# Second mixer of a two-block layer: gate tile of heads 0, 1 behind their value tile, output product woven with the heads, all low parts on VectorE

## Chip, core and metric

One core of one Trainium2 chip. The metric is the device time of one execution in microseconds (us). The kernel before has a median of 1039.7 us over three runs (1038.41 to 1040.13).

## What is computed

Two transformer blocks over 256 tokens of width 1024, in float32. The first block has attention, a gated linear attention and an MLP; the second has an mLSTM mixer, an MLP and a gated embedding. The change touches the second block's mixer and the start of both MLPs:

```python
def mlstm_mixer(xn, w_in, b_gates, head_norm, w_out):
    u = xn @ w_in
    q, k, v, o, g = jnp.split(u, [QK_WIDTH, 2 * QK_WIDTH, 2 * QK_WIDTH + V_WIDTH,
                                  2 * QK_WIDTH + 2 * V_WIDTH], axis=-1)
    ...
    h_fwd = mlstm_scan(q, k, v, g[0], g[1])
    h_bwd = flip(mlstm_scan(flip(q), flip(k), flip(v), flip(g[2]), flip(g[3])))
    h = (h_fwd + h_bwd).transpose(0, 2, 1, 3)
    h = h * lax.rsqrt(jnp.mean(jnp.square(h), axis=-1, keepdims=True) + EPS)
    h = h * head_norm.astype(jnp.float32).reshape(MLSTM_HEADS, MLSTM_DV)
    h = h.reshape(B, S, V_WIDTH) * jax.nn.sigmoid(o.astype(jnp.float32))
    return h.astype(xn.dtype) @ w_out

h = h + mix
h = h + sqrelu_mlp(rmsnorm(h, norm_mlp[i]), mlp_w1[i], mlp_w2[i])
```

There are four heads; head h has 256 of the 1024 columns of `v`, `o` and `w_out`'s rows.

## The kernel before

**Splitting.** Every matrix product is made of three float32r products: low part of the activations by high part of the weights, high by high, high by low (`product`, L583). Weights come in tiles of 1024 x 512, each as four units of 128 x 1024 (512 KB) through a ring of four slots `raw` (SyncE issues the DMA of a unit when the unit four places earlier has been cut, L537 to L541). ScalarE writes the high part of a unit (`split_unit`, L1056, recorded at L1054: a **round**), and then VectorE subtracts it from the unit to get the low part (L1413, recorded at L1411: a **cut**). For the tiles named in `POOL_CUTS` (`mv0`, `mv1`, `mo0`, `mo1`, `wmo0`) GpSimd makes the cut instead (L560). There are two buffers for cut tiles, by the tile's place in the list `SPLIT`, so the round of a tile waits until the product of the tile two places earlier has ended (`wait_used`, L513).

**Order.** All engines walk through one list of steps (`PLAN1`, MLP a, `PLAN2`, MLP b, `PLAN3`), each taking what is its own of a step, in that order; semaphores join them. `PLAN2`, the second mixer, is made by `mixer2_plan` (L248). A step `("mm", tile, g, q)` is piece q of group g of a tile: a group is 128 tokens (or 128-row feature groups) by 512 columns in one PSUM bank of 0 to 3, four pieces a group, and a piece is two row chunks of 128, so six matmuls with 512 moving columns. `Plan.tile` (L160) issues whole groups and puts the other engines' steps behind them; `Plan.woven` (L130) puts the next tile's rounds and cuts, and a list of side steps, between single pieces. Before, the second mixer uses `tile` alone.

**Heads.** Each head passes through four parts (`m_head`): `a`, TensorE broadcasts the running maximum and makes the scores (L957, L960), VectorE subtracts (L1861) and ScalarE takes exp (L1313); `b`, VectorE masks and scales (L1867, L1871); `c`, TensorE makes numerator and denominator (L972, L978); `d`, VectorE divides (L1877 to L1890). Then comes the **merge** in five parts (`merge`): 1, ScalarE sums squares (L1235) and takes Ln and Exp (L1132, L1133: the guess of 1/sqrt) while VectorE scales the sum (L1453); 2, VectorE refines the guess (L1460 to L1463) and multiplies by norm and by the sigmoid of the gate (L1750), which posts `head_ready`; 3, TensorE transposes the head (L846), waiting for `head_ready`; 4, VectorE multiplies by the gain (L1758) and ScalarE makes the high part (L1054); 5, VectorE makes the low part (L1411), which posts `head_lo`. The gate tiles are `mo0` (heads 0, 1) and `mo1` (heads 2, 3); ScalarE takes their sigmoid at L1386. The output product `wmo0`, `wmo1` waits at its chunk pairs for the `head_lo` of heads 0 to 3 in turn (L629).

**Start of an MLP.** `turn` brings the residual into feature-major form in four quarters: TensorE transposes (L689), VectorE multiplies by the gain (L1504; in MLP a also adds a shift, L1507), ScalarE and VectorE make high and low part. Quarters 0, 1 hold chunks 0 to 3 of the 1024 features, quarters 2, 3 chunks 4 to 7. The first product, tile `au0` or `bu0` (`up`, L850), takes its four column blocks one after the other, each over chunks 0 to 7. In MLP b the norm's factor is applied later, so its sums (ScalarE L1123, L1132, L1133, VectorE L1472 and on) come behind the turn, and the rounds and cuts of tile `bu1` behind these sums.

## Time and profile before

| | before |
|---|---|
| median of three runs | 1039.7 us |
| the profiled execution | 1040.79 us |
| its span | 1039.0 us |
| TensorE (matmul) busy | 950.5 us, 91% |
| VectorE busy | 608.9 us, 59% |
| ScalarE busy | 481.6 us, 46% |
| GpSimd busy | 57.4 us, 6% |
| mean granted TensorE clock | 0.953 |

Times inside the profile are microseconds from the start of the span. The second mixer runs from about 657 to 801 us, MLP b from there. "Granted clock" is 1.00 at 2.4 GHz and 0.50 at 1.2 GHz.

### The profile page before, as it was taken

To read this page: it belongs to the slowest core of one execution; us is meant where nothing else is said; L and a number is where in the kernel's file an instruction comes from. 1 tells how busy PE (TensorE), PEld (TensorE's weight loads), DVE (VectorE), ACT (ScalarE), POOL (GpSimd) and SP (SyncE) were. 2 spreads that over 40 slices of the span, in tenths; PEclk is the share of its full clock that TensorE was granted. 3 is DMA by queue.
4 is the path that set the end of the run, shared out by engine and by line. 5 is a ranking of instruction groups with operands and counts; after the bars stand their busy time and mean duration, and the time that the engine had idled before them with its cause. 6 is when DMAs were issued, how large, how long until landed. Compare 5 with 4: busy or idle time off the path is not lost.

```text
span 1039.0 us, 14903 instructions
## 1 busy us (share of the span) xinstructions
PE 950.5 (91%) x5540; PEld 812.5 (78%) x5540; DVE 608.9 (59%) x939; ACT 481.6 (46%) x741; POOL 57.4 (6%) x40
## 2 busy tenths in 40 slices
PE   7799996996999999969999999899959999999965
PEld 1298884886778889959999997897747999999854
DVE  1464898667767667774545557423456555455463
ACT  3244653553566536344435434333473654353372
POOL 0010000000000000000000000055510000000000
PEclk9889998998999999989999999699979999999988
DMA  9563121264335566535654666234315656546421
GB/s 338 165 208 102 61 82 41 86 205 155 122 102 165 197 226 225 185 119 163 201 203 163 194 208 244 82 102 142 108 54 178 197 172 201 194 166 202 158 81 40
DMA packets 44833, 162.01 MB, mean 156 GB/s; under 512 B 5423, under 2 KB 5439, under 8 KB 44784
## 3 DMA queue, kind: packets, MB, share of 16 engines
q1 hardware_dynamic: 42624, 155.21, 44.7%
q0 software_dynamic: 1184, 3.56, 1.0%
q10 hardware_dynamic: 976, 2.55, 0.6%
q8 instruction: 35, 0.57, 0.2%
q14 instruction: 14, 0.11, 0.0%
HBM read 160.25 MB, written 1.05 MB: 155 GB/s over the span
## 4 chain that ended last, share of the span: by engine, by line
PE 80%; DVE 11%; ACT 5%; issue 3%; DMA 1%; ACTq 0%; DVEq 0%
PE bank L590 66%; PE bank L996 2%; PE bank L727 1%; DVE w_lo L1411 1%; ACT w_hi L1054 1%; PE bank L717 1%; DVE arena L1504 1%; DVE arena L1727 1%; PE bank L972 1%; DMA raw<-in_stream 1%; PE bank L748 1%; PE bank L689 1%; ACT arena L1123 1%; PE bank L734 1%; DVE small L1441 1%
## 5 line engine op out<-in xcount | busy, mean ns | idle before, releaser
L1411 DVE TENSOR_TENSOR w_lo<-raw,w_hi 128x1024 fp32r<-128x1024 f32 x226 | 265.1, 1220 | 187.1 <-ACT w_hi L1054 186.7
L1054 ACT ACTIVATE w_hi<-raw 128x1024 fp32r<-128x1024 f32 x246 | 244.7, 1049 | 195.6 <-PE bank L590 173.2
L590 PE MATMUL bank<-act_lo,w_hi 128*128 128x256 f32 x896 | 261.0, 291 | 8.6 <-DVE act_lo L1411 5.8
L590 PE MATMUL bank<-act_hi,w_hi 128*128 128x256 f32 x896 | 258.1, 288 | 0.0
L590 PE MATMUL bank<-act_hi,w_lo 128*128 128x256 f32 x896 | 258.0, 288 | 0.0
L590 PE MATMUL bank<-w_hi,act_lo 128*128 128x512 f32 x592 | 240.4, 406 | 8.0 <-ACT arena L1114 8.0
L590 PE MATMUL bank<-w_hi,act_hi 128*128 128x512 f32 x592 | 233.0, 394 | 0.0
L590 PE MATMUL bank<-w_lo,act_hi 128*128 128x512 f32 x592 | 232.8, 393 | 0.0
L590 PEld LDWEIGHTS bank<-act_lo,w_hi 128*128 128x128 f32 x896 | 176.9, 197 | 13.7 <-DVE act_lo L1411 6.8
L590 PEld LDWEIGHTS bank<-act_hi,w_hi 128*128 128x128 f32 x896 | 176.8, 197 | 0.6
L590 PEld LDWEIGHTS bank<-act_hi,w_lo 128*128 128x128 f32 x896 | 176.6, 197 | 0.0
L590 PEld LDWEIGHTS bank<-w_hi,act_lo 128*128 128x128 f32 x592 | 113.0, 191 | 32.1 <-ACT arena L1114 8.4
L590 PEld LDWEIGHTS bank<-w_lo,act_hi 128*128 128x128 f32 x592 | 112.4, 190 | 24.5
L590 PEld LDWEIGHTS bank<-w_hi,act_hi 128*128 128x128 f32 x592 | 112.9, 191 | 21.2 <-issue 0.5
L560 POOL TENSOR_TENSOR w_lo<-raw,w_hi 128x1024 fp32r<-128x1024 f32 x20 | 48.4, 2452 | 326.2 <-ACT w_hi L1054 326.2
L1114 ACT ACTIVATE arena<-bank 128x512 f32<-128x512 f32 x50 | 29.0, 589 | 50.5 <-PE bank L590 50.5
L1054 ACT ACTIVATE act_hi<-arena 128x512 fp32r<-128x512 f32 x36 | 22.4, 628 | 61.8 <-DVE arena L1504 26.3
L1411 DVE TENSOR_TENSOR act_lo<-arena,act_hi 128x512 fp32r<-128x512 f32 x68 | 45.3, 686 | 6.6 <-ACT act_hi L1054 5.8
L1441 DVE SCALAR_TENSOR_TENSOR small<-raw,silu_c,small 128x512 f32<-128x512 f32 x56 | 42.0, 750 | 3.0 <-DMA raw<-in_stream 1.0
L1208 ACT ACTIVATE arena<-arena 128x256 f32<-128x256 f32 x64 | 24.3, 427 | 36.0 <-DVE arena L1720 35.9
L996 PE MATMUL bank<-raw,silu_c 128*2 128x512 f32 x64 | 30.6, 634 | 6.2 <-DVE silu_c L1909 5.2
L810 PEld LDWEIGHTS bank<-arena 128*128 128x128 f32 x128 | 18.9, 194 | 14.5 <-issue 12.4
(225 smaller groups left out, 824.9 us busy)
## 6 DMA issues: line engine op xcount, KB each, us to landing
raw<-in_stream SPq DMA_DIRECT2D x294, 512.0 KB, 4.4
res<-in_x ACTq DMA_DIRECT2D x1, 1024.0 KB, 8.7
arena<-in_ctx ACTq DMA_DIRECT2D x1, 1024.0 KB, 13.0
res<-in_x POOLq DMA_DIRECT2D x1, 1024.0 KB, 6.9
out<-arena SPq DMA_DIRECT2D x2, 512.0 KB, 2.7
arena<-in_norm_final POOLq DMA_DIRECT2D x1, 512.0 KB, 4.2
arena<-in_ple_b POOLq DMA_DIRECT2D x1, 512.0 KB, 5.7
arena<-in_lvl_mask POOLq DMA_DIRECT2D x1, 448.0 KB, 7.8
```

The source lines that it names most:

```text
L560: pool.tensor_tensor(w_lo[:, SPLIT_AT[n] % 2, at], raw[:, u % RAW], w_hi[:, SPLIT_AT[n] % 2, at].bitcast(F32), ALU.subtract).then_inc(unit ...
L590: last = pe.matmul(o, left, right, start=start and m == 0, stop=stop and m == 2)
L689: last = pe.transpose(psum[4 + b][:, k * P:(k + 1) * P], source[:, t, c:c + P], ident)
L717: pe.matmul(psum[4 + i % 2][:, :], q_t[:, h, t * P:(t + 1) * P], k_t[:, h // (QH // KVH), :], start=True, stop=True).then_inc(score_done, 1)
L727: last = pe.matmul(psum[7][:, t * P:(t + 1) * P], kv[:, c, c0:c0 + HD], prob_t[:, c, :], start=(c == 0), stop=(c == 3))
L810: last = pe.matmul(o[:, t * P:t * P + P], z[:, 0, tile[t]], z[:, 1, queries], start=True, stop=True)
L996: last = pe.matmul(psum[tile][0:2, :], silu_c[:, 2 * part + k, :], raw[:, u % RAW, k, :], start=(part == 0 and k == 0), stop=(part == 3 an ...
L1054: return act.activation(o, i, ACT.Copy)
L1114: act.activation(o, i, ACT.Copy, scale=scale).then_inc(evac_act, 1)
L1208: ins = act.activation(gx_z[k % 3][:, m].rearrange("p (n h t) -> p n h t", h=2, t=LEVELS[k % N_LVL]), crossed(gx_d[k % 2], m, LEVELS[k % N ...
L1411: return dve.tensor_tensor(o, x, hi.bitcast(F32), ALU.subtract)
L1441: ins = dve.scalar_tensor_tensor(out=ada_sum, in0=w, scalar=c, in1=ada_sum, op0=ALU.mult, op1=ALU.add)
```

## The change

- `MIXER2` becomes `mq, mk, mv0, mo0, mv1, mo1, wmo0, wmo1`: the gate tile of heads 0, 1 comes before the value tile of heads 2, 3. With it the stream of weights in DRAM is laid out in that order.
- `POOL_CUTS` is empty: the 20 cuts of GpSimd go to VectorE.
- All tiles of the mixer are woven: rounds, cuts, head parts and merges lie between single pieces. The merges of heads 0, 1 lie in `mv1`, the first part of head 2's merge in `mo1`.
- The output product begins with chunk pairs 0, 1 of all four groups (8 pieces); the sigmoid of `mo1`, the merges of heads 2, 3 and the rounds and cuts of `wmo1` lie between these. Then come the last two pairs of `wmo0`, then those of `wmo1`.
- The turn of MLP b is in two halves: quarters 0, 1 with the last pieces of `wmo1`, quarters 2, 3 behind the first half of the MLP's first product. That product (`first_up`, in both MLPs) now takes all column blocks over chunks 0 to 3, then all over chunks 4 to 7.
- The transposes of a merge use PSUM bank 6, which the head parts `c` use too, so waits are added between them.

```diff
-MIXER2 = ["mq", "mk", "mv0", "mv1", "mo0", "mo1", "wmo0", "wmo1"]
+MIXER2 = ["mq", "mk", "mv0", "mo0", "mv1", "mo1", "wmo0", "wmo1"]
...
-POOL_CUTS = ("mv0", "mv1", "mo0", "mo1", "wmo0")
+POOL_CUTS = ()
...
     p = Plan([("norm", "n3"), ("turn", "n3")])
-    p.steps += p.split("mk")
     a, b, c, d = ([("mhead", x, h) for h in range(GH)] for x in "abcd")
     m = [[("merge", "mix", h, i) for i in range(1, 6)] for h in range(GH)]
-    p.tile("mq", [[("mgates", 0)], [("mgates", 1)]])
-    p.tile("mk", [[("mgates", 2)], [("mgates", 3)]])
-    p.tile("mv0", [[], [a[0]]])
-    p.tile("mv1", [[b[0], a[1], c[0]], [d[0], b[1], a[2], c[1]]])
-    p.tile("mo0", [[d[1], b[2]], [a[3], c[2], ("sigmoid", "mo0"), d[2], b[3]]])
-    p.tile("mo1", [[c[3]],
-                   [m[0][0], m[0][1], d[3], m[1][0], m[0][2], m[1][1], m[2][0], m[0][3], m[1][2], m[0][4],
-                    ("evac", "mo1", 1), ("sigmoid", "mo1"), m[1][3], m[2][1], m[1][4], m[2][2], m[3][0], m[2][3],
-                    m[3][1], m[2][4], m[3][2], m[3][3], m[3][4], ("units",)]])
-    p.tile("wmo0")
-    p.tile("wmo1", last=True)
+    p.woven("mq", [("mgates", 0), ("mgates", 1)])
+    p.woven("mk", [("mgates", 2), ("mgates", 3)])
+    p.woven("mv0", [a[0], b[0], a[1]])
+    p.woven("mo0", [c[0], d[0], b[1], a[2], c[1], d[1]])
+    p.woven("mv1", [("sigmoid", "mo0"), m[0][0], b[2], m[0][1], a[3], m[0][2], m[0][3], m[1][0], m[0][4], m[1][1],
+                    m[1][2], m[1][3], m[1][4]])
+    p.woven("mo1", [("explog",), c[2], d[2], b[3], c[3], d[3], m[2][0]])
+    first = [("mm", n, g, q) for n in ("wmo0", "wmo1") for g in range(2) for q in range(2)]
+    side = [("sigmoid", "mo1"), m[2][1], m[3][0], m[2][2], m[3][1], m[2][3], m[3][2], m[2][4], m[3][3], m[3][4]]
+    at = 0
+    for i, step in enumerate(first):
+        p.steps.append(step)
+        if i < 4:
+            p.steps.append(("round", "wmo1", i))
+        p.steps += side[at:at + 2] if i < 5 else []
+        at += 2
+        if i < 4:
+            p.steps.append(("cut", "wmo1", i))
+    for n in ("wmo0", "wmo1"):
+        p.steps += [("mm", n, 0, 2), ("mm", n, 1, 2)]
+        if n == "wmo1":
+            p.steps += [("round", "bu0", 0), ("cut", "bu0", 0), ("round", "bu0", 1), ("turn", "n4", (0, 1)),
+                        ("cut", "bu0", 1)]
+        p.steps += [("mm", n, 0, 3), ("evac", n, 0), ("mm", n, 1, 3), ("evac", n, 1)]
     return p.steps
...
+            def first_up(tag, name):
+                ts, i = SPLIT_AT[tag + "u0"] % 2, TURN_AT[name]
+                if tag == "a":
+                    turn(name)
+                for half in range(2):
+                    if half == 1 and tag == "b":
+                        turn(name, (2, 3))
+                    pe.wait_ge(turn_done, 4 * i + 2 + 2 * half)
+                    for g in range(2):
+                        for b in range(2):
+                            col = (2 * g + b) * P
+                            for k in range(4 * half, 4 * half + 4):
+                                if g == 0 and b == 0 and k % 2 == 0:
+                                    wait_cut(pe, UNIT[tag + "u0", k // 2])
...
             def mlp(tag, name):
-                turn(name)
-                up(tag, 0, 0, acts_wait=name)
+                first_up(tag, name)
...
                 if name in SCALED_LATER:
-                    turn(name)
+                    split_unit("bu0", 2)
+                    turn(name, (2, 3))
+                    split_unit("bu0", 3)
                     norm_sums(name, res)
```

The last piece of the diff is VectorE's; ScalarE gets the rounds of units 2, 3 of `bu0` and then the high parts of quarters 2, 3 ahead of its square sums.

**How the steps move.** ScalarE, from the end of the fourth head's exp (L1313) to the second norm, before (L1114 takes a group out of PSUM, L1386 is the sigmoid, L1235 the squares of a head, L1132 and L1133 its Ln and Exp):

```order
L1313 ACTIVATE arena<-arena 128x768
L1114 ACTIVATE arena<-bank 128x512
L1054 ACTIVATE w_hi<-raw 128x1024
L1386 ACT_TABLE_LOAD
L1386 ACTIVATE arena<-arena 128x2x512
L1054 ACTIVATE w_hi<-raw 128x1024 x3
L1114 ACTIVATE arena<-bank 128x512
L1235 ACTIVATE arena,stat<-arena 128x256 x2
L1132 ACT_TABLE_LOAD
L1132 ACTIVATE stat<-stat 128x2
L1133 ACT_TABLE_LOAD
L1133 ACTIVATE stat<-stat 128x2
```

and after, from head 0's norm to head 1's, inside `mv1` (L1164 and L1165 are the old L1132 and L1133, L1086 a round or a high part, L1347 the exp of head 3, L1146 a group, L1267 the squares):

```order
L1164 ACT_TABLE_LOAD
L1164 ACTIVATE stat<-stat 128x2
L1165 ACT_TABLE_LOAD
L1165 ACTIVATE stat<-stat 128x2
L1086 ACTIVATE w_hi<-raw 128x1024
L1347 ACTIVATE arena<-arena 128x768
L1146 ACTIVATE arena<-bank 128x512
L1086 ACTIVATE w_hi<-raw 128x1024
L1086 ACTIVATE act_hi<-arena 128x2x2x128
L1267 ACTIVATE arena,stat<-arena 128x256 x2
```

Head 1's squares stood right behind head 0's norm; now an exp, a group, two rounds and a high part stand between, and behind them follow the same two table loads with Ln and Exp.

TensorE, where heads are transposed, before (L846 a transpose, L590 the products):

```order
L590 MATMUL bank<-w_lo,act_hi 128x512
L846 MATMUL bank<-consts,arena 128x128 x16
L590 MATMUL bank<-w_hi,act_lo 128x512
L590 MATMUL bank<-w_hi,act_hi 128x512
L590 MATMUL bank<-w_lo,act_hi 128x512
```

and after (L860, L602), from head 2's transposes, two pieces into the output product, to head 3's, two pieces later; those of heads 0 and 1 lie in the same way inside `mv1`, three pieces apart:

```order
L860 MATMUL bank<-consts,arena 128x128 x4
L602 MATMUL bank<-w_hi,act_lo 128x512
L602 MATMUL bank<-w_hi,act_hi 128x512
L602 MATMUL bank<-w_lo,act_hi 128x512
...
L602 MATMUL bank<-w_lo,act_hi 128x512
L860 MATMUL bank<-consts,arena 128x128 x4
```

All 16 transposes stood together ahead of the output product; now each head's four stand between pieces, and TensorE waits at each for that head's `head_ready`.

## Rows read from the trace of the kernel before

**Rows 1.** windows: mixer, its end, turn and first product, second product

```profile
core 0: us, PE busy (x) PEld busy (x) DVE busy (x) ACT busy (x) POOL busy (x), PEclk, DMA share, GB/s
681.00:762.60 81.60, 80.75 (x417) 66.56 (x418) 31.89 (x79) 37.02 (x52) 48.44 (x20) 1.00 0.39 129
762.64:801.30 38.66, 27.20 (x115) 21.97 (x114) 21.62 (x42) 20.61 (x32) 0.00 (x0) 0.82 0.32 109
801.30:818.70 17.40, 14.99 (x114) 14.75 (x113) 12.20 (x22) 12.30 (x21) 1.64 (x3) 0.90 0.41 129
818.70:830.30 11.60, 11.60 (x98) 11.57 (x97) 6.62 (x7) 5.66 (x7) 0.00 (x0) 1.00 0.85 277
```

**Rows 2.** timeline of TensorE, the four heads' transposes: start, length, idle before

```profile
762.64 0.60 PE L846 MATMUL bank<-consts,arena 128*128 128x128 f32 x4
765.37 0.63 PE L846 MATMUL bank<-consts,arena 128*128 128x128 f32 x4 [2.14 <-DVE arena L1758]
771.88 1.12 PE L846 MATMUL bank<-consts,arena 128*128 128x128 f32 x4 [5.88 <-DVE arena L1750]
776.44 1.11 PE L846 MATMUL bank<-consts,arena 128*128 128x128 f32 x4 [3.44 <-DVE arena L1750]
```

**Rows 3.** windows with the clock at half

```profile
653.10:662.00 8.90, 7.98 (x36) 7.61 (x37) 7.84 (x11) 5.66 (x8) 0.00 (x0) 0.50 0.01 2
805.50:808.90 3.40, 3.40 (x16) 3.40 (x17) 1.78 (x3) 2.84 (x8) 0.00 (x0) 0.50 0.68 233
```

**Rows 4.** chain of waits: start, length; 48 products, then parts a and c

```profile
729.68 11.05 PE bank L590 x48
740.73 1.05 PE bank L957 x2
742.84 2.59 PE bank L972 x12
745.43 1.23 PE bank L978 x12
```

**Rows 5.** timeline of VectorE: part b, part d to its end, four cuts

```profile
720.80 0.68 DVE L1867 TENSOR_TENSOR arena<-arena,consts 128x512 f32<-128x512 f32 x1
721.52 1.15 DVE L1871 SCALAR_TENSOR_TENSOR arena<-bank,arena 128x256 f32<-128x256 f32 x4
...
758.56 0.15 DVE L1877 TENSOR_SCALAR stat<-bank 128x4 int32<-128x4 int32 x1
760.87 0.16 DVE L1453 TENSOR_SCALAR stat<-stat 128x2 f32<-128x2 f32 x1
...
780.00 4.63 DVE L1411 TENSOR_TENSOR w_lo<-raw,w_hi 128x1024 fp32r<-128x1024 f32 x4 [0.33 <-ACT w_hi L1054]
```

**Rows 6.** timeline of ScalarE: exp, group out, sigmoid, squares to guess

```profile
743.24 0.84 ACT L1313 ACTIVATE arena<-arena 128x768 f32<-128x768 f32 x1 [7.32 <-DVE arena L1861]
...
767.17 0.58 ACT L1114 ACTIVATE arena<-bank 128x512 f32<-128x512 f32 x1
767.77 1.28 ACT L1386 ACT_TABLE_LOAD   x1
769.06 1.06 ACT L1386 ACTIVATE arena<-arena 128x1024 f32<-128x1024 f32 x1
770.54 0.40 ACT L1235 ACTIVATE arena<-arena 128x256 f32<-128x256 f32 x1
...
774.40 0.20 ACT L1133 ACTIVATE stat<-stat 128x2 f32<-128x2 f32 x1
```

**Rows 7.** timeline at the start of MLP b: TensorE, then ScalarE

```profile
801.13 1.91 PE L689 MATMUL bank<-consts,res 128*128 128x128 f32 x16
...
806.56 0.62 ACT L1123 ACTIVATE arena<-res 128x512 f32<-128x512 f32 x1
...
812.19 3.89 ACT L1054 ACTIVATE w_hi<-raw 128x1024 fp32r<-128x1024 f32 x4
```

**Rows 8.** timeline of TensorE at the start of MLP a

```profile
465.78 0.58 PE L590 MATMUL bank<-act_lo,w_hi 128*128 128x256 f32 x1 [0.63 <-DVE act_lo L1411]
```

More of the change, by code:

```diff
@@ L671, in mm, with turn @@
                     last.then_inc(group_done, 1)
-            def turn(name):
+            def turn(name, quarters=range(4)):
                 i = TURN_AT[name]
                 source = res if name in SCALED_LATER else x_norm
-                for b in range(4):
+                for b in quarters:
                     t, half = b % TT, b // TT
@@ L838, in merge @@
                 pe.wait_ge(head_ready, n + 1)
+                bank = psum[6]
                 if name == "mix":
-                    pe.wait_ge(mh_sd, GH)
-                bank = psum[6 if name == "gla" else 5]
+                    at = PLAN2.index(("merge", name, h, part))
+                    pe.wait_ge(mh_out, sum(s[:2] == ("mhead", "d") for s in PLAN2[:at]))
                 if n >= 1:
@@ L967, in m_head @@
                         pe.wait_ge(mh_out, h)
+                    at = PLAN2.index(("mhead", part, h))
+                    if any(s[0] == "merge" and s[3] == 4 for s in PLAN2[:at]):
+                        pe.wait_ge(head_y, GH + sum(s[0] == "merge" and s[3] == 4 for s in PLAN2[:at]))
                     terms = {(0, 0): [(0, 0)], (0, 1): [(0, P), (1, 0)], (1, 0): [(0, T), (1, P)], (1, 1): [(1, T)]}
@@ L1133, in guess, with turn @@
                 act.activation(stat[:, 6, 0:n], stat[:, 3, 0:n], ACT.Exp, scale=-0.5).then_inc(guess_ready, 1)
-            def turn(name):
+            def turn(name, quarters=range(4)):
                 i, y = TURN_AT[name], turn_y
                 half = T if name == "n1" else 0
-                for b in range(4):
+                for b in quarters:
                     act.wait_ge(turn_y_ready, 4 * i + b + 1)
@@ L1276, in mlp @@
             def mlp(tag, name):
[L1277 to L1278 removed]
+                if tag == "b":
+                    for j in (2, 3):
+                        split_unit("bu0", j)
+                    turn(name, (2, 3))
                 square_sum(name, res)
@@ L1484, in norm, with turn @@
                                       ALU.mult).then_inc(norm_ready, 1)
-            def turn(name):
+            def turn(name, quarters=range(4)):
                 i, y = TURN_AT[name], turn_y
@@ L1498, in lo @@
                     lo_part(act_lo[:, s, c:c + P], y[:, b], act_hi[:, s, c:c + P]).then_inc(turn_done, 1)
-                for b in range(4):
+                for b in quarters:
                     dve.wait_ge(turned, 4 * i + b + 1)
```

41 lines of the change are left out of this document (21 added, 20 removed).

## Prediction, written before the changed kernel had run

> **What bounds the kernel now.** I read the windows of the second mixer first, then TensorE's timeline where it stands still, then the chain of waits, and last the two engines that it waits for. The windows [rows 1] show three different stretches. From 681 us to the end of the last group of `mo1` at 762.6 us TensorE is busy 80.75 of 81.60 us at the full clock: nothing can be gained there, only lost, by 0.85 us of idle at most to win. From there to the end of the output product it takes 38.66 us, of which 27.20 busy, at a mean clock of 0.82. This is the place to look. The turn and the first product of MLP b take 17.40 us with 2.41 idle at a clock of 0.90, and the second product 11.60 us without a gap. In TensorE's timeline [rows 2] the hole in the middle stretch is seen: the transposes of the four heads wait 2.14, 5.88 and 3.44 us for VectorE, and the last two take 1.12 and 1.11 us where the first took 0.60, since the clock has fallen. What it costs to have fallen is in [rows 3]: 8.90 us at 0.50 at the mixer's start, after MLP a has drained, and 3.40 us after the 2.41 us of idle at the turn. Work at 0.50 takes twice its time, so these cost about 4.4 and 1.7 us.
>
> **Durations.** A piece is six of 48 products in 11.05 us, 1.38 us; parts a and c are 2.11 us (740.73 to 742.84) and 3.82 us (2.59 + 1.23) [rows 4]. On VectorE part b is 1.87 us, part d 2.31 us (758.56 to 760.87), a cut 1.16 us (4.63 / 4) [rows 5]. On ScalarE an exp is 0.84 us, a group out of PSUM about 0.6, a table load 1.28 and the sigmoid behind it 1.06, and a head's norm 4.06 us from the start of its squares (770.54) to the end of Exp (774.60) [rows 6]; from there to the head's transposes it takes VectorE 1.83 us, to 776.44 [rows 2, 6]. A round is 0.97 us (3.89 / 4) [rows 7].
>
> **Term 1, up to the end of `mo1`: +9.4 us.** Until `mv1` the new order hangs nowhere by more than 0.1 us: TensorE runs `mv0` from 693.5, part a of head 0, `mo0` with parts c of heads 0 and 1, and I count 729.6 us for the start of `mv1`. VectorE has the 20 cuts of GpSimd on top, 23.2 us; its 31.9 busy of 81.6 us [rows 1] leaves room for them, and I cost them at nothing but where they stand in front of something, which is counted below. SyncE's transfer of a unit is released by the cut four units earlier; the DMA engines are busy 0.39 of the stretch [rows 1], by my count every unit is released over 6 us before its round, and I cost the new order of the stream at nothing too. ScalarE then takes out the last group of `mo0` (730.2), loads the sigmoid's table, takes the sigmoid (732.55), makes a round (733.5) and begins head 0's squares, with its guess at 737.6. Four waits follow.
> 1. VectorE's scaling of that sum comes ahead of part b of head 2, and stands until the squares are done at 734.55; part b ends at 736.6. TensorE wants part a of head 3 at 735.1: 1.5 us.
> 2. Refining and gate product end at 739.5, TensorE has done part a at 738.7: 0.8 us.
> 3. VectorE gets to part a of head 3 only then, ScalarE's exp ends at 741.75; a group, a round and a high part stand ahead of head 1's squares, which begin at 743.85. The norm's 4.06 and VectorE's 1.83 us give 749.7. TensorE has done its three pieces at 744.25 and now stands at head 1's transposes, with a piece of ready work and all of `mo1` behind it: 5.45 us. This is the largest wait of the new order, and a new one.
> 4. In `mo1`, part d of head 2, a cut and part b of head 3 (5.3 us) stand against three pieces (4.1 us): 1.2 us.
> With 0.1 before these, 9.05 us of waiting takes the place of 0.85. Two sets of transposes come forward, 1.2 us. +9.4, and the end of `mo1` at about 771.8.
>
> **Term 2, from there to the end of the output product: -8.5 us.** Count from the end of `mo1`. VectorE is at part d of head 3 for the time of two pieces, so head 2's guess comes at 1.3 us, the group out at 1.9, a round at 2.9, table and sigmoid at 5.25, the gate product at 7.0. TensorE has done two pieces at 2.8: 4.2 us of waiting, behind it 14 pieces that need no sigmoid. Head 3's norm follows the sigmoid and a round, so its transposes come at 12.1, after two more pieces at 10.4: 1.7 us. Then all is ready: eight pieces, the last four of `wmo1` and eight transposes of the turn (0.95 us, half of 1.91 [rows 7]). 16 x 1.38 + 1.2 + 0.95 + 5.9 = 30.1 us against 38.66 [rows 1].
>
> **Term 3, turn and the first two products: -0.4 us.** The first half of `bu0`'s product (5.8 us) starts at once. Then come 0.95 us of transposes and 2.1 us of waiting for VectorE and ScalarE to finish quarters 2 and 3, since nothing stands behind the transposes but what needs them; then 5.8 us, with 0.4 for the cut of unit 3, which stands behind the turn: 15.0 us where there were 17.40. But ScalarE's square sums now begin at 8.2 us from the end of the mixer, not at 5.3 (806.56), and from there to the first round of `bu1` are 5.6 us [rows 7]. Its cuts come at 15.9 us and each 1.16 us on, the second product takes a unit every 0.72 us: 2.1 us of waiting. 15.0 + 11.6 + 2.1 = 28.7 against 29.0.
>
> **Term 4, MLP a: -0.6 us.** The 0.63 us that TensorE waited for quarter 4 [rows 8] is covered by the first half's 48 products.
>
> **Term 5, the clock: +2.7 us.** Terms 2 and 3 took out what the low clock cost there; new waits bring it back. The trace has no wait of 4 to 6 us with dense products on both sides, so I bound one by its neighbours: nothing, since the transposes behind the 2.14 us still ran in 0.63 us [rows 2]; and 5 us, from the 8.90 us at half and the dearer transposes [rows 2, 3]. I take the 3.40 us, whose surroundings are products like here: 1.7, and 0.5 for transposes at 1.12 instead of 0.60. Wait 3 of term 1 pays that in full, 2.2. Behind the sigmoid's wait, 1.7 of it falls into the wait that follows, 0.5. The waits of term 3 swallow theirs.
>
> A rule speaks against this change: the Trainium skill (TensorE: Matmul & The Clock Gate, "HAM oscillation — how this bites in real kernels") says that TensorE, stopped between bursts, starts each burst at the half clock, so many holes cost more than one. The two half-clock stretches of this trace agree; by that rule each of the two large waits would pay in full, 1.7 us more than my sum.
>
> Sum: 9.4 - 8.5 - 0.4 - 0.6 + 2.7 = **+2.6 us**. The profiled execution took 1040.79 us, 1.1 over the median of the three runs; it would become 1043.4, and the median 1039.7 becomes **1042.3 us**. About 0.2% (2.1 us) is what a measurement of this kernel can tell from no change.
>
> **Rivals.**
> A. *The clock holds* (0.17): waits of 4 and 5 us between dense products leave it at 1.00. For it: 0.63 us for transposes after 2.14 us of idle [rows 2]. Against: it fell after 2.41 us at the turn [rows 1, 3]. Then term 5 is 0: 1039.6 us.
> B. *One table load a norm* (0.06): Ln and Exp share their table, so that the norms of heads 1 and 3, which follow a sigmoid, need 1.28 us less each, and waits shrink by 2.6: 1039.7 us. Against it: between the start of head 2's squares and its Exp there are 4.06 us, of which the squares are 1.05; two loads of 1.28 fill the rest [rows 6], and the order of the changed kernel shows both. The Trainium skill (ScalarE: Activation LUTs, "Table sets: the hidden batching unit") says that Ln and then Exp take one load, from the set that has both; the trace differs.
> C. *The other side, faster* (0.17): the place is head 1's norm on ScalarE. If its squares begin as TensorE's three pieces do, at about 740.1 and not at 743.85, the 5.45 us fall by 3.75 to 1.7, and the clock's 2.2 with them; if ScalarE is that far ahead, the 0.8 us go too: 6.75 less, 1035.5 us. It decides at 738: the exp of head 3 must be through by then. For it: ScalarE is busy only 37 of 81.6 us [rows 1]. Against: what stands ahead of it waits for VectorE, not for ScalarE's time.
> D. *Two long falls* (0.13): each large wait is followed by 9 us at half, as at 653 [rows 3]: 4.9 and 3.2 us, term 5 becomes 8.1, 1047.7 us. Against: the products there were smaller and followed transposes.
>
> **Numbers.** The forecast has 0.47, its own range 1041.8 to 1045.0. Faster by over 0.2%: C, 0.17. Within 0.2%: A and B, 0.23. Slower: the forecast and D, 0.60. The range from 1036.0 to 1046.5 takes in half of C and of D, and leaves out under 0.2.
>
> **What would show it.** In the profile of the changed kernel: one wait of 5 to 6 us at the transposes of head 1 and one of about 4 at head 2's, shorter ones at part a of head 3 and at head 3's transposes; the end of `mo1` about 9 to 11 us later than 762.6; 30 to 32 us from there to the end of the output product; about 2 us idle behind the second quarters' transposes and again at the start of the second product; one stretch at 0.50 behind each of the two large waits; GpSimd without subtractions. The prediction is wrong if head 1's transposes don't wait, if the clock stays at 1.00 through the large waits, or if MLP b takes longer to its second product than 29 us.

## The result, and the profile after

| | before | after |
|---|---|---|
| median | 1039.7 us (7 runs, 1038.41 to 1040.61) | 1042.56 us (7 runs, 1041.74 to 1043.75) |
| ratio | | 1.0029, 95% interval 1.0018 to 1.0041 |
| profiled execution, its span | 1040.79, 1039.0 us | 1042.02, 1040.2 us |
| mean granted clock | 0.953 | 0.958 |
| VectorE, GpSimd busy | 608.9, 57.4 us | 626.2, 8.9 us |

The change costs 2.9 us. The windows of the changed kernel, as in [rows 1]: the mixer to the end of `mo1`, the output product, turn and first product of MLP b, second product.

```profile
core 0: us, PE busy (x) PEld busy (x) DVE busy (x) ACT busy (x) POOL busy (x), PEclk, DMA share, GB/s
681.00:771.73 90.73, 82.25 (x409) 66.84 (x408) 51.09 (x106) 39.12 (x57) 0.00 (x0) 0.96 0.33 110
771.73:802.14 30.41, 25.62 (x115) 20.69 (x114) 16.95 (x33) 16.59 (x25) 0.00 (x0) 0.94 0.32 104
802.14:817.81 15.67, 13.14 (x104) 12.30 (x103) 8.72 (x19) 9.07 (x17) 1.58 (x3) 1.00 0.56 186
817.81:831.42 13.61, 12.39 (x98) 11.78 (x97) 11.31 (x12) 8.45 (x11) 0.00 (x0) 1.00 0.73 244
```

The end of `mo1` is at 771.73, which was 762.60, although `mv0` starts earlier (691.20, was 693.48). The output product, 38.66 us before, takes 30.41 us at a clock of 0.94, and MLP b's two first products 29.28 us. What was idle has moved forward: 8.5 of the 90.73 us ahead of it. TensorE's rows with idle time before them (start, length, the wait in brackets) answer to [rows 2]; L986 is part a, L860 a head's transposes, L1004 part c, L702 the turn, L602 products.

```profile
734.61 1.09 PE L986 MATMUL bank<-arena,consts 4*128 4x512 f32 x2 [1.52 <-issue]
737.39 0.66 PE L860 MATMUL bank<-consts,arena 128*128 128x128 f32 x4 [0.63 <-DVE arena L1784]
747.27 1.11 PE L860 MATMUL bank<-consts,arena 128*128 128x128 f32 x4 [5.13 <-DVE arena L1784]
764.83 2.86 PE L1004 MATMUL bank<-arena 128*128 128x256 f32 x12 [1.20 <-DVE arena L1907]
778.60 0.66 PE L860 MATMUL bank<-consts,arena 128*128 128x128 f32 x4 [4.11 <-DVE arena L1784]
784.28 0.63 PE L860 MATMUL bank<-consts,arena 128*128 128x128 f32 x4 [0.68 <-DVE arena L1792]
811.38 0.39 PE L602 MATMUL bank<-act_lo,w_hi 128*128 128x256 f32 x1 [2.34 <-DVE act_lo L1445]
818.55 0.39 PE L602 MATMUL bank<-act_lo,w_hi 128*128 128x256 f32 x1 [0.74 <-DVE w_lo L1445]
```

The longest wait, 5.13 us, stands at head 1's transposes. On ScalarE (its timeline) head 1's squares come behind the exp of head 3, a group, a round and a high part, and two table loads follow them:

```profile
738.67 0.85 ACT L1347 ACTIVATE arena<-arena 128x768 f32<-128x768 f32 x1 [2.17 <-DVE arena L1897]
...
740.85 0.62 ACT L1086 ACTIVATE act_hi<-arena 128x512 fp32r<-128x512 f32 x1
741.37 0.41 ACT L1267 ACTIVATE arena<-arena 128x256 f32<-128x256 f32 x1
...
742.42 1.28 ACT L1164 ACT_TABLE_LOAD   x1
743.72 0.20 ACT L1164 ACTIVATE stat<-stat 128x2 f32<-128x2 f32 x1
743.94 1.28 ACT L1165 ACT_TABLE_LOAD   x1
745.24 0.20 ACT L1165 ACTIVATE stat<-stat 128x2 f32<-128x2 f32 x1
```

The windows at half clock, which answer to [rows 3], lie at the two large waits and nowhere else from 681 us to the second product of MLP b. The first begins at 745.30, 2 us before the wait ends, so 4.83 us of it are work. The 3.40 us at the seam are gone, though TensorE waits 2.34 us there:

```profile
745.30:752.10 6.80, 4.83 (x14) 3.97 (x15) 4.06 (x9) 2.83 (x5) 0.00 (x0) 0.51 0.40 134
779.40:782.80 3.40, 3.40 (x10) 2.69 (x9) 2.28 (x8) 3.26 (x5) 0.00 (x0) 0.52 0.55 164
```

### The profile page after: what moved, and what is told of

It is laid out like the page before. It is cut to its first block, busy times and chain, and to the rows that moved or that the text cites. A ratio compares the mean times of both kernels' runs of the same rounds, so it can differ in the third digit from the quotient of the medians.

```text
span 1040.2 us, 14900 instructions
## 1 busy us (share of the span) xinstructions
PE 949.8 (91%) x5540; PEld 809.2 (78%) x5540; DVE 626.2 (60%) x959; ACT 480.9 (46%) x740; POOL 8.9 (1%) x20
## 4 chain that ended last, share of the span: by engine, by line
PE 77%; DVE 12%; ACT 6%; issue 3%; DMA 1%; DVEq 0%; ACTq 0%
PE bank L602 64%; PE bank L1028 2%; DVE w_lo L1445 2%; PE bank L740 1%; ACT w_hi L1086 1%; PE bank L1004 1%; PE bank L730 1%; DVE arena L1538 1%; ACT arena L1155 1%; DVE arena L1761 1%; DMA raw<-in_stream 1%; PE bank L823 1%; PE bank L761 1%; PE bank L702 1%; PE bank L747 1%
## 5 line engine op out<-in xcount | busy, mean ns | idle before, releaser
L1445 DVE TENSOR_TENSOR w_lo<-raw,w_hi 128x1024 fp32r<-128x1024 f32 x246 | 290.1, 1220 | 195.5 <-ACT w_hi L1086 195.1
L1086 ACT ACTIVATE w_hi<-raw 128x1024 fp32r<-128x1024 f32 x246 | 246.4, 1049 | 195.2 <-PE bank L602 169.9
L602 PE MATMUL bank<-act_lo,w_hi 128*128 128x256 f32 x896 | 259.2, 289 | 9.6 <-DVE act_lo L1445 5.4
L602 PE MATMUL bank<-act_hi,w_hi 128*128 128x256 f32 x896 | 255.8, 285 | 0.0
L602 PE MATMUL bank<-act_hi,w_lo 128*128 128x256 f32 x896 | 255.5, 285 | 0.0
L602 PE MATMUL bank<-w_hi,act_lo 128*128 128x512 f32 x592 | 241.8, 408 | 8.0 <-ACT arena L1146 8.0
L602 PE MATMUL bank<-w_hi,act_hi 128*128 128x512 f32 x592 | 234.1, 395 | 0.0
L602 PE MATMUL bank<-w_lo,act_hi 128*128 128x512 f32 x592 | 233.7, 395 | 0.0
L602 PEld LDWEIGHTS bank<-act_lo,w_hi 128*128 128x128 f32 x896 | 174.2, 194 | 15.8 <-DVE act_lo L1445 6.3
L602 PEld LDWEIGHTS bank<-act_hi,w_hi 128*128 128x128 f32 x896 | 174.3, 195 | 0.7
L602 PEld LDWEIGHTS bank<-act_hi,w_lo 128*128 128x128 f32 x896 | 174.2, 194 | 0.0
L602 PEld LDWEIGHTS bank<-w_hi,act_lo 128*128 128x128 f32 x592 | 113.5, 192 | 32.1 <-ACT arena L1146 8.4
L602 PEld LDWEIGHTS bank<-w_lo,act_hi 128*128 128x128 f32 x592 | 113.0, 191 | 24.7
L602 PEld LDWEIGHTS bank<-w_hi,act_hi 128*128 128x128 f32 x592 | 113.3, 191 | 21.4 <-issue 0.5
L1146 ACT ACTIVATE arena<-bank 128x512 f32<-128x512 f32 x50 | 28.9, 588 | 51.6 <-PE bank L602 51.6
L1086 ACT ACTIVATE act_hi<-arena 128x512 fp32r<-128x512 f32 x36 | 22.5, 630 | 63.6 <-DVE arena L1538 24.9
L823 PE MATMUL bank<-arena 128*128 128x128 f32 x128 | 20.2, 282 | 10.5 <-DVE arena L1761 10.4
## 6 DMA issues: line engine op xcount, KB each, us to landing
res<-in_x ACTq DMA_DIRECT2D x1, 1024.0 KB, 8.8
arena<-in_ctx ACTq DMA_DIRECT2D x1, 1024.0 KB, 13.3
res<-in_x POOLq DMA_DIRECT2D x1, 1024.0 KB, 8.0
```

The lines of the kernel that those rows point to most:

```text
L602: last = pe.matmul(o, left, right, start=start and m == 0, stop=stop and m == 2, skip_group_check=shared)
L823: last = pe.matmul(o[:, t * P:t * P + P], z[:, 0, tile[t]], z[:, 1, queries], start=True, stop=True)
L1086: return act.activation(o, i, ACT.Copy)
L1146: act.activation(o, i, ACT.Copy, scale=scale).then_inc(evac_act, 1)
L1445: return dve.tensor_tensor(o, x, hi.bitcast(F32), ALU.subtract)
```

## Experiments

Twelve kernels ran. "Against the changed kernel" means its median, 1042.56 us.

### e1: the subtractions back on GpSimd

```diff
-POOL_CUTS = ()
+POOL_CUTS = ("mv0", "mo0", "mv1", "mo1", "wmo0")
```

> The changed kernel with the hi/lo subtractions of mv0, mo0, mv1, mo1 and wmo0 back on GpSimd (20 of them). Theory of the prediction: the new waits are made by the order of ScalarE's and VectorE's work, not by VectorE's load (busy 45 of 81.6 us), so only cuts that stand ahead of something count: one cut of 1.2 us ahead of part b of head 3, one ahead of head 0's transposes. The wait at head 1's transposes (5.13 us) stays above 4 us, and the time is 0 to 2 us below the changed kernel, 1040.5 to 1042.6. Rival (the 20 cuts are what costs): the wait falls below 3 us and the time is back at that of the kernel before, 1039.7, or under it. Second rival: a subtraction on GpSimd is slower than the 1.2 us on VectorE and comes late ahead of a product, then it is slower than the changed kernel.

Measured: 1043.98 us (5 runs), ratio 1.0043 to before, interval 1.003 to 1.0055; it overlaps the changed kernel's. It isn't under the changed kernel, so the first theory and the first rival both miss. The wait at head 1 is 4.66 us, as the theory had it, but the second rival was near the mark for another reason. VectorE's timeline, then GpSimd's:

```profile
732.04 1.50 DVE L1487 TENSOR_SCALAR stat<-stat 128x2 f32<-128x2 f32 x1 [3.98 <-ACT arena L1267]
736.19 2.97 DVE L1784 SCALAR_TENSOR_TENSOR arena<-arena,stat 128x256 f32<-128x256 f32 x2
```

```profile
731.14 2.37 POOL L572 TENSOR_TENSOR w_lo<-raw,w_hi 128x1024 fp32r<-128x1024 f32 x1 [6.11 <-ACT w_hi L1086]
736.32 2.56 POOL L572 TENSOR_TENSOR w_lo<-raw,w_hi 128x1024 fp32r<-128x1024 f32 x1 [2.80 <-ACT w_hi L1086]
```

A scaling that takes 0.17 us in the changed kernel takes 1.50 here, and head 0's gate product (two instructions) 2.97 where it takes 0.88; head 1's takes 2.96, from 748.16 on. Each ends within 0.3 us of the end of the subtraction beside it (731.14 + 2.37; 736.32 + 2.56; 748.28 + 2.56). So VectorE doesn't run slower beside GpSimd here, it waits for the end. The Trainium skill (SBUF — State Buffer, "SBUF: two separate sides") says so of VectorE operations with two SBUF inputs beside a GpSimd operation that reads SBUF: one has the port pair for its whole instruction and the other blocks; the gate products agree. In the old order the heads' gate products ran when GpSimd had nothing to do (0.00 in the second window of [rows 1]), in the new one those of heads 0 and 1 run beside its subtractions.

### e11: the subtractions of the kernel before on VectorE

```diff
-POOL_CUTS = ("mv0", "mv1", "mo0", "mo1", "wmo0")
+POOL_CUTS = ()
```

This is `before` with that line alone.

> The kernel before with one part of the change alone: its 20 subtractions of the mixer on VectorE, in the places where GpSimd made them. e1 showed VectorE instructions that last until the end of the GpSimd subtraction beside them (the gate product 2.97 us where it takes 0.88). In the kernel before the gate products of the heads show 0.88 us each, as no subtraction ran beside them. Theory: so the part is worth nothing in the old order, 0 to 1.5 us more than before, 1039.6 to 1041, since blocks of four (4.6 us) stand ahead of the gates there. Rival (the release of the shared resource gains everywhere): 1 us or more below the kernel before.

Measured: 1045.65 us (5 runs), ratio 1.0048, interval 1.0035 to 1.0062. Both theories miss: the part costs nearly 6 us in the old order. VectorE's timeline, then TensorE's row of part a of head 1:

```profile
707.44 4.63 DVE L1411 TENSOR_TENSOR w_lo<-raw,w_hi 128x1024 fp32r<-128x1024 f32 x4 [2.35 <-ACT w_hi L1054]
...
712.70 1.15 DVE L1871 SCALAR_TENSOR_TENSOR arena<-bank,arena 128x256 f32<-128x256 f32 x4
...
714.00 1.40 PE L957 MATMUL bank<-arena,consts 4*128 4x512 f32 x2 [3.79 <-DVE arena L1871]
```

Four subtractions in a row stand ahead of part b of head 0 (L1871 is its end), since the old plan splits a tile in one go. Part a of head 1 waits 3.79 us for it, and behind it the clock is at half (0.50 from 716 to 719 us); at head 1's transposes 3.52 us are waited where there were 2.14. The expectation named the blocks and then priced them at 1.5 us. So "20 subtractions on VectorE" has no price of its own: in the new order, one by one behind the pieces, they cost nothing that can be told (e1 against the changed kernel), in the old one, in blocks of four, 6 us. That it is the blocks rests on the rows above; the two orders differ in more than that, and no run has blocks in the new one.

### e2 and e7: one table set for Ln and Exp

```diff
-    return p.steps
+    return [x for s in p.steps for x in ([s, ("explog",)] if s[0] == "sigmoid" else [s])]
```

This edit in `mixer2_plan` of the changed kernel (e2) and of the kernel before (e7). The step `explog` loads by hand the table set that holds Ln and Exp. The changed kernel has one already, at the start of `mo1`, and head 2's norm there needs no other load; in e2 it is dropped.

> The changed kernel with the table set that holds Ln and Exp loaded by hand behind each sigmoid of the second mixer. The order shows what goes: two loads before Ln and Exp in the norms of heads 0, 1 and 3, in the norm of MLP b and in that of the tail; one load behind each sigmoid comes. Theory of the prediction (rows of 1.28 us a load, and ScalarE's norm ends the wait at head 1's transposes): that wait falls from 5.13 by 2.56 to about 2.6 us, the wait behind the sigmoid of mo1 (4.11) stays within 1.3 us of what it is, the wait at the start of the second product of MLP b (0.74 and 3 times 0.16) goes, and the tail gains up to 2.6: 5 to 8 us less, 1034.5 to 1037.5, with the half clock after head 1 shorter or gone. Rival (rival B of the prediction had it as the state of things; here the question is whether a load costs its 1.28 us on the path): VectorE's chain sets the end, and no wait falls by more than 1 us: 1041 to 1042.5. Rival on the clock: the wait falls as forecast, but the half clock stays as long as it is (some 7 us), and the gain is 2 us smaller.

> The kernel before, with the table set of Ln and Exp loaded by hand behind its two sigmoids of the second mixer (the same edit as e2). Five norms lose two loads each, two loads come. It asks whether the change pays once the norms are short. Theory: rows 2 and 6 have ScalarE's norms end the waits at heads 2 and 3 (5.88 and 3.44 us), loads in both: about 1.3 to 2.6 less in the heads, 2.6 at the tail, up to 2.6 at the head of MLP b where it is hidden by the first product: 4 to 6 us below the kernel before, 1033.7 to 1035.7, the same as e2 (1035.8) within 2 us. Rival: the norms matter to the new order alone, the kernel before gains only the tail's part, 1037 to 1038.

Measured: e2 1035.8 us (7 runs, 1031.45 to 1038.32), 6.8 under the changed kernel; e7 1034.22 us (6 runs), ratio 0.9949, interval 0.9937 to 0.9961, 5.4 under before. Both times lie where the theories had them. TensorE's waits in e2 with its row of part c of head 3, then the waits in e7:

```profile
735.01 1.09 PE L986 MATMUL bank<-arena,consts 4*128 4x512 f32 x2 [2.95 <-issue]
746.27 0.66 PE L860 MATMUL bank<-consts,arena 128*128 128x128 f32 x4 [2.36 <-DVE arena L1784]
761.86 2.75 PE L1004 MATMUL bank<-arena 128*128 128x256 f32 x12
775.53 1.11 PE L860 MATMUL bank<-consts,arena 128*128 128x128 f32 x4 [4.11 <-DVE arena L1784]
```

```profile
763.81 1.09 PE L846 MATMUL bank<-consts,arena 128*128 128x128 f32 x4 [2.41 <-DVE arena L1758]
768.94 1.11 PE L846 MATMUL bank<-consts,arena 128*128 128x128 f32 x4 [4.05 <-DVE arena L1750]
772.57 1.12 PE L846 MATMUL bank<-consts,arena 128*128 128x128 f32 x4 [2.51 <-DVE arena L1750]
```

In e2 the wait at head 1 falls from 5.13 to 2.36 us, about the two loads of 1.28. The one at part a of head 3 grows from 1.52 to 2.95: the new load stands between the sigmoid and head 0's squares, and VectorE waits for their sum ahead of part b. The 1.20 us at part c of head 3 are gone too, and not by the loads: without `explog` `mo1` has six side steps in place of seven, `woven` spreads them anew, and parts c and d of head 2 and part b of head 3 come one piece earlier, so that four pieces and not three stand against VectorE's work. That wait is 1.20 us in each of e3 to e6, e8 and e9, which keep the `explog` and VectorE's cuts. So some 1.2 of e2's 6.8 us are the price of a step's place; e7, whose edit moves nothing, is the clean measure of the loads. In e7 the waits of 5.88 and 3.44 us [rows 2] become 4.05 and 2.51. In both, the tail's product waits less too (7.99 us in the changed kernel and before, 5.84 and 5.83 with the edit). Rule and trace now fit together: the Trainium skill (ScalarE: Activation LUTs, "Table sets: the hidden batching unit") has Ln and then Exp at one load, from the set with both. That is so once this set is loaded by hand; the loads that the compiler places take one for each. With short norms the old order (e7) is ahead of the new one (e2) by 1.6 us in the medians, but the intervals overlap (e2: 0.995 to 0.9982), so these runs can't tell them apart.

### e3 and e5: head 1's norm early, and its gate product too

```diff
 e3
-    ... b[2], m[0][1], a[3], m[0][2], m[0][3], m[1][0], m[0][4], m[1][1],
+    ... b[2], m[0][1], m[1][0], a[3], m[0][2], m[0][3], m[0][4], m[1][1],
 e5, with e3
+    p.steps.remove(m[1][1])
+    p.steps.insert(p.steps.index(("cut", "mo1", 2)), m[1][1])
```

> The changed kernel with one step moved: the norm of head 1 (squares, Ln, Exp) stands ahead of part a of head 3 on ScalarE and VectorE, where it stood behind it and behind a group out of PSUM, a round and a high part. Nothing is added or taken away. This is rival C of the prediction brought about. Theory of the prediction: the squares begin at about 736.5 us and not at 741.4, so head 1's gate product ends before TensorE has done its pieces (744.2): the wait of 5.13 us falls to under 1, and the half clock behind it goes, 2 us; part of it returns, since rounds of mo1 and the group come 3 us later: 5 to 7 us less, 1035.5 to 1037.5. Rival (VectorE is the bound): the wait comes back at part c or b of the next heads and the gain is under 2 us.

Measured: 1041.4 us (11 runs), ratio 1.0016, interval 1.0007 to 1.0025, 1.2 us under the changed kernel with overlapping intervals, not 5 to 7. The rival's size is right, but the wait didn't come back elsewhere: it never went, 4.82 us. ScalarE's timeline, then VectorE's:

```profile
741.04 0.21 ACT L1165 ACTIVATE stat<-stat 128x2 f32<-128x2 f32 x1
741.15 0.83 ACT L1347 ACTIVATE arena<-arena 128x768 f32<-128x768 f32 x1
...
742.36 1.05 ACT L1086 ACTIVATE w_hi<-raw 128x1024 fp32r<-128x1024 f32 x1
...
743.44 1.23 DVE L1445 TENSOR_TENSOR w_lo<-raw,w_hi 128x1024 fp32r<-128x1024 f32 x1 [2.00 <-ACT w_hi L1086]
...
745.97 0.88 DVE L1784 SCALAR_TENSOR_TENSOR arena<-arena,stat 128x256 f32<-128x256 f32 x2
```

ScalarE has head 1's Exp done at 741.25, 4.2 us earlier than in the changed kernel. But now its round is late (742.36), VectorE's subtraction of that round stands in VectorE's queue ahead of head 1's refining (745.18) and gate product (745.97), and the wait ends as before. The step that was moved also pushes head 0's transposes one piece back in the weave, and their wait of 0.63 us is gone; with the 0.31 at head 1 that is most of the 1.2 us.

> The kernel with head 1's norm early (e3) and one more step moved: head 1's refining and gate product stand ahead of the third subtraction of mo1 on VectorE. The trace of e3 has the norm on ScalarE done at 741.25 us, 4.2 us earlier than in the changed kernel, but VectorE stands 2.00 us at that subtraction, which waits for a round behind part a of head 3, and takes 1.9 us for it and for a low part; the gate product ends at 746.9. Theory now (VectorE's order is the second half of wait 3): the gate product ends at about 742.4, TensorE has come to the transposes at 742.1, the wait of 4.82 falls under 1 us and the half clock of 6.8 us behind it goes: 4 to 7 us below e3 (1041.4), 1034.5 to 1037.5. Rival (the time returns at the next part c, whose part b and subtraction now start later): 1 to 3 us below e3. Rival on the clock: the wait goes and the low clock comes elsewhere: 3 to 4.5 us below e3.

Measured: 1036.38 us (10 runs), ratio 0.9969, interval 0.9958 to 0.9979; 5.0 us under e3 and 6.2 under the changed kernel, as the theory had it. TensorE's rows for part a of head 3 and the transposes of heads 0 and 1, then VectorE's row of head 1's gate product:

```profile
736.17 1.57 PE L988 MATMUL bank<-arena,consts 4*128 4x512 f32 x2 [1.52 <-issue]
742.10 1.05 PE L862 MATMUL bank<-consts,arena 128*128 128x128 f32 x4
745.96 0.60 PE L862 MATMUL bank<-consts,arena 128*128 128x128 f32 x4
```

```profile
744.59 0.88 DVE L1786 SCALAR_TENSOR_TENSOR arena<-arena,stat 128x256 f32<-128x256 f32 x2
```

Neither set of transposes waits. But the clock had fallen in this profile already at part a (1.57 us for a row of 1.09), and TensorE came to head 1's transposes at 745.96, some 3 us later than in e3; the gate product ends at 745.47, also 1.56 us late since VectorE waits for head 0's transposes ahead of it. By these rows a wait of about 1 us would be left at full clock, an estimate; in e12, whose clock holds and whose norms are shorter, it is 1.25 us. This profiled execution, 1037.91 us, is one of the slowest of the ten and lies where the clock's rival has it; the fastest took 1033.58.

So wait 3 was held by two queues, one behind the other, and moving the step in one of them is worth some 1.2 us, hardly more than can be told, in both 6.2.

### e4 and e8: the seam to MLP b

e4 puts the turn back in one piece, with all of `bu0`'s rounds and cuts ahead of the end of the output product. e8 keeps the halves and moves TensorE's second two quarters:

```diff
                 for half in range(2):
-                    if half == 1 and tag == "b":
-                        turn(name, (2, 3))
                     pe.wait_ge(turn_done, 4 * i + 2 + 2 * half)
                     for g in range(2):
+                        if half == 0 and g == 1 and tag == "b":
+                            turn(name, (2, 3))
```

> The changed kernel with the seam to MLP b as before: the four quarters of the turn together behind the output product, bu0's subtractions ahead of its end; the product in half chunks stays. Theory of the prediction: the two ways are worth the same within 1 us (term 3 was -0.4): quarters 2 and 3 cost a wait of 2.34 us now, the whole turn one of about 2.4. It gives 1042 to 1043.5, and up to 1.7 more if the clock falls at the turn as it did in the kernel before. Rival: splitting the turn was worth it, 2 us or more slower (1044.5 and up). Rival on the other side: the late square sums are what costs, 1 us or more faster (under 1041.5).

> The changed kernel with the transposes of quarters 2 and 3 between the two column groups of the first half of bu0's product, where they stood behind both. TensorE takes them 2.9 us earlier, with 2.9 us of ready products behind them. Theory of term 3 (2.34 us of waiting because nothing stands behind the transposes; 0.74 and three times 0.16 at the second product, because the square sums come late): both go, 2.3 to 3.5 us less, 1039 to 1040.3. Rival (VectorE's residual is late, so the transposes themselves wait): 1.4 us or less, since the wait moves ahead of the transposes. Rival (SyncE's stream ends a wait later in MLP b): no gain at all.

Measured: e4 1043.08 us (5 runs), 0.5 over the changed kernel with overlapping intervals: turning in halves is worth next to nothing, as term 3 said. e8 1039.56 us (12 runs), 3.0 under. The two rows of e8 are the transposes of quarters 2 and 3 and the next row that waits, the first of the second product:

```profile
806.00 1.03 PE L702 MATMUL bank<-consts,res 128*128 128x128 f32 x8
816.55 0.39 PE L602 MATMUL bank<-act_lo,w_hi 128*128 128x256 f32 x1 [0.75 <-DVE w_lo L1445]
```

The 2.34 us are gone. The 0.75 us at the second product stayed, as did the three waits of 0.16 us behind it: ScalarE's square sums come 2 us earlier, but so does the product. The theory's larger end counted them as gone.

### e6 and e9: the output product between the heads

```diff
 e6
+    p.steps += side
     for i, step in enumerate(first):
...
-        p.steps += side[at:at + 2] if i < 5 else []
 e9
-        p.steps += side[at:at + 2] if i < 5 else []
+        p.steps += side.get(i, [])
```

with, in e9, `side = {0: [("sigmoid", "mo1"), m[2][1]], 1: [m[3][0]], 3: [m[2][2], m[3][1], m[2][3]], 4: [m[2][4]], 6: [m[3][2], m[3][3]], 7: [m[3][4]]}`.

> The changed kernel with the output product no longer begun between the heads: the sigmoid of mo1 and all steps of heads 2 and 3 stand ahead of its first piece. Theory of the prediction (term 2: the eight ready pieces cover the heads): head 2's transposes come 6 to 7 us behind mo1 and head 3's some 5 us later, nothing beside them; 7 to 10 us more than the changed kernel, 1049.5 to 1052.5. Rival (the heads' chain is as long in either order and the pieces were never the limit): under 3 us more.

> The changed kernel with the heads' transposes set later among the ready pieces of the output product: head 2's behind four pieces and not two, head 3's behind seven and not four. Nothing is added. Theory (term 2: what stands ready covers a wait, and eight pieces are ready at the end of mo1): the wait of 4.11 us at head 2 falls by two pieces of 1.38 us to about 1.4, the one of 0.68 at head 3 goes, and the half clock of 3.4 us behind it with them or not: 3 to 5 us below the changed kernel, 1037.5 to 1039.5. Rival (head 3's low part is late for the last pieces of wmo0, so the wait only moves there): 1 us or less below it, 1041.5 to 1042.6.

Measured: e6 1046.93 us (6 runs, 1044.08 to 1047.79), 4.4 us over the changed kernel, between the two theories. Its waits at heads 2 and 3:

```profile
778.14 1.12 PE L859 MATMUL bank<-consts,arena 128*128 128x128 f32 x4 [5.90 <-DVE arena L1783]
782.87 1.09 PE L859 MATMUL bank<-consts,arena 128*128 128x128 f32 x4 [3.61 <-DVE arena L1791]
```

9.5 us in place of 4.8. The two sets come where the theory had them, 5.9 us behind `mo1` and 4.7 us on. What it had wrong is the price: the changed kernel waits 4.8 us at the same places, so only 4.7 are new. e9: 1039.08 us (12 runs, 1037.21 to 1042.79), 3.5 under the changed kernel; the runs spread over 5.6 us. TensorE's rows of e9, part a of head 3 (two rows), then the waits:

```profile
733.55 1.53 PE L985 MATMUL bank<-arena,consts 4*128 4x512 f32 x2 [1.51 <-issue]
735.01 2.08 PE L988 MATMUL bank<-arena 128*128 128x256 f32 x4
746.20 0.66 PE L859 MATMUL bank<-consts,arena 128*128 128x128 f32 x4 [2.71 <-DVE arena L1783]
775.35 0.66 PE L859 MATMUL bank<-consts,arena 128*128 128x128 f32 x4 [1.38 <-DVE arena L1783]
783.04 0.63 PE L859 MATMUL bank<-consts,arena 128*128 128x128 f32 x4 [2.10 <-DVE arena L1791]
```

Head 2's wait fell as forecast, 4.11 to 1.38; head 3's grew from 0.68 to 2.10, so the rival has a share. From the end of `mo1` to the first product of `bu0` (768.4 to 796.7) it takes 28.3 us against 30.2 in the changed kernel (771.7 to 802.0), so about 2 us belong to the edit. The rest of the profiles' difference (4.8 us, as the profiled execution, 1037.22 us, is one of e9's fastest) lies ahead of it, where the instructions are the same in both kernels: 1 us before the mixer, and 2.3 us from there to the end of `mo1`. There, in e9's profile, the clock had fallen already at part a of head 3 (1.53 and 2.08 us for rows of 1.09 and 1.13), so TensorE came later to head 1's transposes and waited 2.71 and not 5.13 us.

### e10 and e12: all of it

e10 joins e2, e5, e8 and e9, with head 2's norm ahead of part c of head 3 and the sigmoid of `mo1` ahead of a round. e12 moves one step more:

```diff
-    p.woven("mv1", [("sigmoid", "mo0"), m[0][0], b[2], m[0][1],
+    p.woven("mv1", [("sigmoid", "mo0"), b[2], m[0][0], m[0][1],
```

> The changed kernel with all that the single edits showed: the one table set (e2), head 1's norm and gate product early (e5), quarters 2 and 3 turned between the column groups (e8), the transposes later in the output product (e9), and two new steps of the same kind, head 2's norm ahead of part c of head 3 and the sigmoid of mo1 ahead of a round. Theory (the waits are made by the order of the two vector engines and by the norms' length, and each edit removes its own): no wait over 2 us from mv0 to the second product of MLP b; from 1042.6 the gains of 6.8 (e2), 6.2 (e5), 3.0 (e8) and 3 to 5 (e9), less 2.4 to 5 that e2 and e5 both take from wait 3: 1027 to 1030. Rival (VectorE or the stream is the bound of the stretch once the waits are short): the gains don't add, 1031 to 1034, with new waits for subtractions or for part b.

> e10 with one step moved: part b of head 2 ahead of the scaling of head 0's square sum on VectorE (wait 1 of term 1). In e10 VectorE stands 5.41 us at that scaling until ScalarE's squares are done (733.25), part b ends at 735.2, and TensorE waits 2.94 us at part a of head 3, the only wait over 1 us left in the stretch; the clock is at 0.50 from about 734 to 741 behind it. Theory: part b then ends at about 730, the wait goes, and with it the stretch at half clock (5.3 us of work in 6.8 us at 0.55): 2.9 plus 2.5 to 3.4 us less than e10's 1025.0, 1018.5 to 1020.5. Rival on the clock (the fall isn't made by this wait alone): the wait goes but a stretch at half clock stays somewhere in the mixer: 2.5 to 3.2 us less, 1021.8 to 1022.5.

Measured: e10 1024.97 us (5 runs), ratio 0.9857, interval 0.9843 to 0.9872, 2 us better than its theory. The terms named there add up to 1024.0 to 1028.6, not to 1027 to 1030. One wait over 2 us is left, 2.94 at part a of head 3, where the theory had none. e12: 1022.89 us (5 runs), ratio 0.9834, interval 0.9821 to 0.9848, 0.4 us above the rival's range. It is the fastest kernel here, 17 us under before and 20 under the changed kernel. The windows around part a of head 3 and behind it, e10, then e12:

```profile
733.50:741.00 7.50, 5.70 (x11) 3.48 (x12) 6.74 (x18) 4.31 (x12) 0.00 (x0) 0.56 0.19 70
741.00:760.00 19.00, 19.00 (x96) 16.08 (x95) 13.88 (x28) 7.75 (x14) 0.00 (x0) 0.99 0.36 112
```

```profile
733.50:741.00 7.50, 6.63 (x28) 4.38 (x26) 6.63 (x20) 5.82 (x16) 0.00 (x0) 1.00 0.29 81
741.00:760.00 19.00, 18.30 (x95) 15.74 (x96) 12.51 (x24) 7.92 (x15) 0.00 (x0) 1.00 0.48 152
```

The 2.94 us of waiting and the window at 0.56 are gone in e12. Yet it gained 2.1 us by the medians (2.9 between the profiles) and not 5.4: in place of one wait there are two, 0.32 us at head 0's transposes and 1.25 at head 1's, since TensorE is earlier, and in its profile the mixer starts 0.8 us later.

## Why the prediction was right or wrong

The sum was +2.6 us, the medians say +2.9. The same stretches read from the two traces (+11.4, -8.25, +0.5, -0.8) add up to +2.9, but the two profiled executions differ by 1.2 us only (term 5 says where the rest went), so that match is in part luck. Step by step:

- **Term 1 (+9.4, of it 9.05 of waits): right in size.** The waits are 1.52, 0.63, 5.13 and 1.20 us against 1.5, 0.8, 5.45 and 1.2. From the start of `mv0` to the end of `mo1` it is 80.53 us where it was 69.1, so +11.4, with 11.6 forecast (9.4 and the clock's 2.2).
- **The mechanism of wait 3: half right.** The prediction put it down to what stands ahead of head 1's squares on ScalarE. Its times hold: the squares begin at 741.37 and TensorE comes to the transposes at 742.14, forecast 743.85 and 744.25, and `mv0` starts 2.3 us earlier than counted. Its cause is one of two. e3 moved ScalarE's norm and 0.3 us of the wait went; e5 moved VectorE's part as well, and none is left in its profile (1.25 us in e12, at full clock). Rival C's working (the squares earlier by 3.75, so the wait shorter by 3.75) is refuted by e3: VectorE's order holds the wait where ScalarE doesn't.
- **The cuts of GpSimd, costed at nothing: right here, the reason incomplete.** Room on VectorE was the argument. e11 has the same room and loses 6 us; in the new order they come singly. That they gain something (e1 is 1.4 us slower by the medians, but not told apart by the intervals), through gate products that no longer block, wasn't in the prediction.
- **Term 2 (-8.5): right in size.** 30.41 us against 38.66, so -8.25, with -8.0 forecast once the clock's 0.5 is counted in. Head 2's wait is 4.11 (4.2), head 3's 0.68 (1.7); the half clock between them, which term 5 let that wait swallow for all but 0.5, took 1.7. e6 shows that the interleaving as such is worth 4.4 us.
- **Term 3 (-0.4): wrong in sign, small.** The prediction's own figures, 28.7 against 29.0, give -0.3. From the end of the output product to the end of the second product it is 29.28 us; before it was 28.8 (to 830.08; the window of [rows 1] ends at 830.30), so +0.5. That is also over the 29 us which the prediction named as a sign of being wrong. The quarters wait 2.34 (2.1) and the second product 1.2 (2.1), but the first product takes 15.67 us and not 15.0: its second half takes 6.4 us from 811.38 on, where 6.2 were counted, the wait 0.24 more and the transposes 0.1. e4 says that the halves are worth some 0.5 us, which its interval can't tell from nothing, and e8 confirms the reason given for the wait, that nothing stands behind the transposes.
- **Term 4 (-0.6): right.** The wait of 0.63 us is gone. MLP a ends at 647.6, was 648.4, although it starts 0.5 us later; what the other 0.7 us of that stretch are stays open.
- **Term 5 (+2.7): right in size, not to be relied on.** Half clock comes with both large waits, 4.83 and 3.4 us of work, which by half their length cost 2.4 and 1.7, where 2.2 and 1.7 were counted; so rival A is out, and D (9 us each) too. But where the fall comes is not fixed by the program: see e9. In the changed kernel's own trace the mixer's start was 1.5 us better than before (mean clock 0.80 against 0.72 in its first 27.9 us), at the same instructions of TensorE, which is why the spans differ by 1.2 us only. The first product behind the mixer's turn takes 0.55 us at the low clock in the profile before and in e4's, and 0.35 or 0.36 in the other twelve.
- **Rival B** was wrong as a statement of how things are, and is worth 5.4 us as an edit to the kernel before (e7), the more surely measured of e2 and e7. The norm of 4.06 us that it reads in [rows 6] is head 3's, not head 2's; the working stands.

What stays open: why the clock falls behind a wait of 1.5 us in some profiles (e5, e6, e9) and not in others (the changed kernel, e3, e4, e8), and how much of e9's 3.5 us is its own. Parts of the change that weren't tried alone: the new order of the value and gate tiles, the `explog` at the start of `mo1`, and the half-chunk product in MLP a.

## What to carry to other kernels

A wait that ends on one engine may be held by a second one right behind it: before moving a step in one queue, read in the other what stands ahead of the step that follows, and move both. Where a plan spreads steps over pieces by their number, adding or dropping one moves others: compare the whole order before a gain is put down to the edit. The price of work on an engine with room is set by how it is cut up and what it stands in front of, not by its sum. And count the table loads inside a chain that TensorE waits for: here they were the cheapest thing to take out.

## What the runs showed of the hardware

- Beside a GpSimd subtraction VectorE's gate products last until its end, within 0.3 us: 2.97 us for 0.88, and a scaling of 128 x 2 values 1.50 us for 0.17 (e1).
- A subtraction of 128 x 1024 takes 1.22 us on VectorE and 2.42 us on GpSimd (e1).
- A table load takes 1.28 us each time. With the set of Ln and Exp loaded by hand behind each sigmoid, twelve loads for six norms go and two come (e7), in the changed kernel ten for five (e2).
- The same instructions behind the same wait of 1.5 us ran at full clock in one profile (part a 1.09 us) and at half in another (1.53 us). A low clock ahead of a wait for VectorE is paid in part by the wait, which shrinks: 5.13 us became 2.71 (e9).
